# Scan of a hybrid SSD trunk: the diagonal outputs of two pairs of heads in every second period

**Trace summary.** The page is one execution under the profiler, slowest core; times in us unless marked ns, Lnnn a source line. Parts: engine busy times, 40 slices in busy tenths (PEclk is TensorE's granted clock), DMA queues, the critical chain, the costliest instruction groups (busy, mean ns, idle before and its releaser), DMA issues.

```text
span 1144.0 us, 14656 instructions
## 1 busy us (share of the span) xinstructions
PE 1136.2 (99%) x5724; PEld 953.3 (83%) x5724; DVE 682.9 (60%) x783; ACT 522.4 (46%) x613; POOL 33.8 (3%) x91
## 2 busy tenths in 40 slices
PE   9999999999999999999999999999999999999998
PEld 8888888888888898888888888899888888888886
DVE  5778778888754855665565312497665555552124
ACT  5667676767433643434444211475434344342213
POOL 6000001010000000000000000000000000000000
PEclk9999999999999999999999999999999999999999
DMA  8234344443232323232332332512232322323221
GB/s 273 75 131 143 116 128 129 129 129 129 74 111 74 111 97 113 86 110 81 102 101 82 111 111 92 184 38 74 93 109 76 109 92 91 110 77 116 102 74 74
DMA packets 85390, 121.74 MB, mean 106 GB/s; under 512 B 4215, under 2 KB 71391, under 8 KB 85344
## 3 DMA queue, kind: packets, MB, share of 16 engines
q1 hardware_dynamic: 85162, 121.02, 31.7%
q10 hardware_dynamic: 182, 0.07, 0.0%
HBM read 118.92 MB, written 2.16 MB: 106 GB/s over the span
## 4 chain that ended last, share of the span: by engine, by line
PE 99%; DVE 0%; issue 0%; POOL 0%; DVEq 0%; ACT 0%; POOLq 0%
PE bank L1001 28%; PE bank L300 18%; PE bank L301 18%; PE bank L302 18%; PE bank L505 6%; PE bank L782 2%; PE bank L791 1%; PE bank L422 1%; PE bank L741 1%; PE bank L714 1%; PE bank L1175 1%; PE bank L769 0%; PE bank L1190 0%; PE bank L1191 0%; PE bank L1192 0%; PE bank L445 0%
## 5 line engine op out<-in xcount | busy, mean ns | idle before, releaser
L300 PE MATMUL bank<-h_hi,w_hi 128*128 128x512 f32 x928 | 364.3, 393 | 0.0
L302 PE MATMUL bank<-h_hi,w_lo 128*128 128x512 f32 x928 | 361.4, 389 | 0.0
L301 PE MATMUL bank<-h_lo,w_hi 128*128 128x512 f32 x928 | 361.1, 389 | 0.0
L270 DVE TENSOR_TENSOR w_lo<-raw,w_hi 128x2048 fp32r<-128x2048 f32 x90 | 206.2, 2291 | 216.8 <-ACT w_hi L265 216.8
L524 DVE SCALAR_TENSOR_TENSOR tmp<-bank,par,tmp 128x511 f32<-128x511 f32 (+2 forms) x248 | 184.8, 747 | 134.7 <-ACT tmp L515 121.8
L265 ACT ACTIVATE w_hi<-raw 128x2048 fp32r<-128x2048 f32 x90 | 171.5, 1905 | 152.3 <-PE bank L1001 152.3
L300 PEld LDWEIGHTS bank<-h_hi,w_hi 128*128 128x128 f32 x928 | 174.3, 188 | 37.3 <-issue 1.6
L302 PEld LDWEIGHTS bank<-h_hi,w_lo 128*128 128x128 f32 x928 | 174.2, 188 | 36.5
L301 PEld LDWEIGHTS bank<-h_lo,w_hi 128*128 128x128 f32 x928 | 174.3, 188 | 36.2 <-issue 0.7
L515 ACT ACTIVATE tmp<-bank,par 128x512 f32<-128x512 f32 x112 | 86.3, 775 | 228.9 <-PE bank L302 208.6
L1001 PE MATMUL bank<-w_hi,act_hi 128*128 128x512 f32 x348 | 107.2, 389 | 0.0
(11 more groups left out here) (192 smaller groups left out, 1020.1 us busy)
## 6 DMA issues: line engine op xcount, KB each, us to landing
raw<-in_ffn_w_up SPq DMA_DIRECT2D x44, 1024.0 KB, 5.0
raw<-in_ffn_w_down SPq DMA_DIRECT2D x22, 1024.0 KB, 4.8
raw<-in_ssd_w_in SPq DMA_DIRECT2D x19, 1024.0 KB, 5.3
decay<-ac_dram SPq DMA_DIRECT2D x16, 512.0 KB, 4.6
raw<-in_ssd_w_out SPq DMA_DIRECT2D x8, 1024.0 KB, 4.9
from_start<-ac_dram SPq DMA_DIRECT2D x32, 128.0 KB, 4.4
xres<-in_x SPq DMA_DIRECT2D x4, 512.0 KB, 5.5
result<-xres SPq DMA_DIRECT2D x3, 512.0 KB, 2.6
```

What stands on the lines that cost most here:

```text
L270: dve.tensor_tensor(lo[:], raw[n % 2][:], hi[:].bitcast(F32), ALU.subtract).then_inc(lo_ready, 1)
L300: pe.matmul(dst, wh, xh, start=first, stop=False, **kw)
L301: pe.matmul(dst, wh, xl, start=False, stop=False, **kw)
L302: return pe.matmul(dst, wl, xh, start=False, stop=last, **kw)
```

**Timings so far.**

| | before |
|---|---|
| median of 3 runs | 1145.79 us |
| profiled execution, its time | 1145.68 us |
| its span | 1144.0 us |
| PE / DVE / ACT busy | 99% / 60% / 46% |
| granted TensorE clock, mean | 0.999 |
| PE / DVE / ACT busy in the window 80 to 300 us (the scan), of 220 | 220.00 / 180.37 / 154.16 us |
| chain that ended last | PE 99% |
| decay rows from DRAM, 512 KB, issue to landing (median) | 4.6 us |

**Computes.**

```python
xbc = silu(causal_depthwise_conv(xbc, conv_w, conv_b))
xdt = xf * dtc[..., None]
decay = segsum_decay(a_cum)                      # exp of masked differences
y_diag = einsum('bcgls,bcgrls,bcsgrp->bclgrp', cb, decay, xdt)
...
y_off = einsum('bclgn,bcgrpn,bcgrl->bclgrp', cc, prev, exp(a_cum))
y = y_diag + y_off + d_skip[:, None] * xh
y = y * silu(z)
y = y * rsqrt(mean(y * y, group) + EPS) * norm_w
return y @ w_out
```

**Modification.** In the first 14 periods the diagonal outputs of an even period are put off to the odd period behind it, where both pairs' products run one after the other (yd of the even pair, then of the odd pair). The odd pair's goes into the gate's bank after the gate was read. Gate, xdt and the scaled off-diagonal output get second buffers, placed in the tiles pre_b and post_b; the two norm weights that lay in these are loaded after the scan. DVE finishes the odd pair first, then does the next difference, then finishes the even pair. ScalarE squares both pairs in the next even period. The last two periods stay as they were.

```diff
--- before.py
+++ after.py
@@ -149,6 +149,9 @@
             heads_in = sb("heads_in", [P, 3, HEADS], scope=scope)
             neg_a = sb("neg_a", [P, HEADS], scope=scope)
             d_pair = sb("d_pair", [P, IB], scope=scope)
+            gates = [gate[:, :], pre_b[:, 0:T]]
+            xdts = [xdt[:, :], post_b[:, 32:32 + T]]
+            y_offs = [tmp[:, 3, :], pre_b[:, T:2 * T]]
             fold = sb("fold", [P, HEADS], scope=scope)
         mixer.close()
         with ExitStack() as scope:
@@ -211,7 +214,7 @@
         x_tok_mm, xdt_ready, xde_ready = sem("x_tok_mm"), sem("xdt_ready"), sem("xde_ready")
         diff_ready, relu_ready, exp_ready, m_ready = sem("diff_ready"), sem("relu_ready"), sem("exp_ready"), sem("m_ready")
         fs_ready, yo_mm, yd_mm, gate_ready = sem("fs_ready"), sem("yo_mm"), sem("yd_mm"), sem("gate_ready")
-        y_step, y_done = sem("y_step"), sem("y_done")
+        yo_taken, yd_taken, y_added, y_done = sem("yo_taken"), sem("yd_taken"), sem("y_added"), sem("y_done")
         ysq_ready, ysq_added, sum_mm = sem("ysq_ready"), sem("ysq_added"), sem("sum_mm")
         grms_ready, gs_ready = sem("grms_ready"), sem("gs_ready")
         yn_ready, y_hi_ready, y_ready = sem("yn_ready"), sem("y_hi_ready"), sem("y_ready")
@@ -690,7 +693,7 @@
 
         def start_load(sp, p):
             if p >= 2:
-                sp.wait_ge(y_step, 3 * (p - 2) + 1)
+                sp.wait_ge(yo_taken, p - 1)
             for h in range(2):
                 sp.dma_start(from_start[h * HD:(h + 1) * HD, p % 2, :],
                              ac_dram[2 * p + h:2 * p + h + 1, :].to_broadcast([HD, T])).then_inc(fs_in[p % 2], 16)
@@ -741,10 +744,20 @@
                 mm = pe.transpose(bank[:, TOK_BANK, cs(c)], xbc[:, p, cs(c)], ident[:])
             mm.then_inc(x_tok_mm, 1)
 
+        PAIRED = IB - 2
+
+        def yd_bank(p):
+            return Z_BANK if p % 2 and p < PAIRED else YD_BANK
+
+        def y_place(p):
+            return p if p >= PAIRED else p - 1 if p % 2 else p + 1
+
         def z_pe(pe, p):
             n = S_Z + 2 * (p // 2)
             if p % 2 == 0:
                 pe.wait_ge(lo_ready, n + 1)
+                if p:
+                    pe.wait_ge(yd_taken, y_place(p - 1) + 1)
             if p:
                 pe.wait_ge(gate_ready, p)
             block_product(pe, bank[:, Z_BANK, :], n % 2, p % 2).then_inc(z_done, 1)
@@ -775,27 +788,38 @@
             if p % QPG == 0:
                 pe.wait_ge(off_ready, 3 * (p // QPG + 1))
             if p:
-                pe.wait_ge(y_step, 3 * (p - 1) + 1)
+                pe.wait_ge(yo_taken, p)
             for c in range(1, NCH):
                 froms = [i for i, (a, b) in enumerate(OFF) if b == c]
                 for i in froms:
                     mm = pe.matmul(bank[:, YO_BANK, cs(c)], xde[:, i, :], cb_off[p // QPG % 2][:, i, :],
                                    start=i == froms[0], stop=i == froms[-1])
             mm.then_inc(yo_mm, 1)
+
+        def yd_pe(pe, p):
             pe.wait_ge(xdt_ready, p + 1)
             pe.wait_ge(m_ready, p + 1)
-            if p:
-                pe.wait_ge(y_step, 3 * (p - 1) + 2)
+            if yd_bank(p) == Z_BANK:
+                pe.wait_ge(gate_ready, p + 1)
+            elif p == IB - 1:
+                pe.wait_ge(yd_taken, y_place(p - 1) + 1)
+            elif p:
+                pe.wait_ge(yd_taken, y_place(p - 2) + 1)
             for c in range(NCH):
                 for h in range(2):
-                    mm = pe.matmul(bank[h * HD:(h + 1) * HD, YD_BANK, cs(c)],
-                                   xdt[:, c * P + h * HD:c * P + (h + 1) * HD], decay[:, p % 2, h, cs(c)],
+                    mm = pe.matmul(bank[h * HD:(h + 1) * HD, yd_bank(p), cs(c)],
+                                   xdts[p % 2][:, c * P + h * HD:c * P + (h + 1) * HD], decay[:, p % 2, h, cs(c)],
                                    start=True, stop=True)
             mm.then_inc(yd_mm, 1)
 
         def scan_pe(pe, k):
             z_pe(pe, k)
             y_pe(pe, k)
+            if k >= PAIRED:
+                yd_pe(pe, k)
+            elif k % 2:
+                yd_pe(pe, k - 1)
+                yd_pe(pe, k)
             if k + 1 < IB:
                 x_tok_pe(pe, k + 1)
             if k % QPG == 0 and k:
@@ -828,12 +852,12 @@
 
         def gate_act(act, p):
             act.wait_ge(z_done, p + 1)
-            if p:
-                act.wait_ge(y_done, p)
-            act.activation(gate[:, :], bank[:, Z_BANK, :], ACT.Silu).then_inc(gate_ready, 1)
+            if p >= 2:
+                act.wait_ge(y_done, y_place(p - 2) + 1)
+            act.activation(gates[p % 2], bank[:, Z_BANK, :], ACT.Silu).then_inc(gate_ready, 1)
 
         def square_act(act, p):
-            act.wait_ge(y_done, p + 1)
+            act.wait_ge(y_done, y_place(p) + 1)
             if p % QPG == 0:
                 if p:
                     act.wait_ge(sum_mm, p // QPG)
@@ -868,10 +892,12 @@
             n = S_X + 2 + k
             if k and k + 1 < IB:
                 tap_act(act, X0 + k + 1)
-            if k:
-                square_act(act, k - 1)
+            if k and k % 2 == 0:
+                square_act(act, k - 2)
             if k % 2 == 0:
                 split_hi(act, n, 0, (blk_done, X0 + k + 2))
+            if k and (k % 2 == 0 or k > PAIRED):
+                square_act(act, k - 1)
             if k + 1 < IB:
                 silu_act(act, X0 + k + 1)
             gate_act(act, k)
@@ -908,9 +934,9 @@
             heads = slice(2 * p, 2 * p + 2)
             tok = bank[:, TOK_BANK, :].rearrange("p (c h d) -> p c h d", h=2, d=HD)
             dve.wait_ge(x_tok_mm, p + 1)
-            if p:
-                dve.wait_ge(yd_mm, p)
-            dve.tensor_tensor(xdt[:, :].rearrange("p (c h d) -> p c h d", h=2, d=HD), tok,
+            if p >= 2:
+                dve.wait_ge(yd_mm, p - 1)
+            dve.tensor_tensor(xdts[p % 2].rearrange("p (c h d) -> p c h d", h=2, d=HD), tok,
                               dt[:, :, heads].unsqueeze(3).to_broadcast([P, NCH, 2, HD]),
                               ALU.mult).then_inc(xdt_ready, 1)
             if p:
@@ -926,18 +952,22 @@
         def y_off_dve(dve, p):
             dve.wait_ge(fs_ready, p + 1)
             dve.wait_ge(yo_mm, p + 1)
-            dve.tensor_tensor(tmp[:, 3, P:], bank[:, YO_BANK, P:], from_start[:, p % 2, P:],
-                              ALU.mult).then_inc(y_step, 1)
+            dve.tensor_tensor(y_offs[p % 2][:, P:], bank[:, YO_BANK, P:], from_start[:, p % 2, P:],
+                              ALU.mult).then_inc(yo_taken, 1)
 
         def y_dve(dve, p):
+            at = y_place(p) + 1
             dve.wait_ge(yd_mm, p + 1)
-            dve.scalar_tensor_tensor(tmp[:, 2, :], xbc[:, p, :], d_pair[:, p:p + 1], bank[:, YD_BANK, :],
-                                     ALU.mult, ALU.add).then_inc(y_step, 1)
-            dve.wait_ge(y_step, 3 * p + 2)
-            dve.tensor_tensor(tmp[:, 2, P:], tmp[:, 2, P:], tmp[:, 3, P:], ALU.add).then_inc(y_step, 1)
-            dve.wait_ge(y_step, 3 * p + 3)
+            if at > 1:
+                dve.wait_ge(y_done, at - 1)
+            dve.scalar_tensor_tensor(tmp[:, 2, :], xbc[:, p, :], d_pair[:, p:p + 1], bank[:, yd_bank(p), :],
+                                     ALU.mult, ALU.add).then_inc(yd_taken, 1)
+            dve.wait_ge(yd_taken, at)
+            dve.wait_ge(yo_taken, p + 1)
+            dve.tensor_tensor(tmp[:, 2, P:], tmp[:, 2, P:], y_offs[p % 2][:, P:], ALU.add).then_inc(y_added, 1)
+            dve.wait_ge(y_added, at)
             dve.wait_ge(gate_ready, p + 1)
-            dve.tensor_tensor(xbc[:, p, :], tmp[:, 2, :], gate[:, :], ALU.mult).then_inc(y_done, 1)
+            dve.tensor_tensor(xbc[:, p, :], tmp[:, 2, :], gates[p % 2], ALU.mult).then_inc(y_done, 1)
 
         def grr_dve(dve, g, chunks):
             dve.wait_ge(grms_ready, g + 1)
@@ -963,7 +993,7 @@
                 taps_dve(dve, X0 + k + 1)
             if k % 2 == 0:
                 split_lo(dve, n)
-            if k + 1 < IB:
+            if k + 1 < IB and (k % 2 == 0 or k > PAIRED):
                 diff_dve(dve, k + 1)
             if q == 2 and 0 < g < G - 1:
                 grr_dve(dve, g - 1, [2, 3])
@@ -972,7 +1002,12 @@
             y_off_dve(dve, k)
             if k % 2 == 1 and k + 1 < IB:
                 split_lo(dve, n)
-            y_dve(dve, k)
+            if k >= PAIRED:
+                y_dve(dve, k)
+            elif k % 2:
+                y_dve(dve, k)
+                diff_dve(dve, k + 1)
+                y_dve(dve, k - 1)
             if k + 1 < IB:
                 x_dt_dve(dve, k + 1)
                 mask_dve(dve, k + 1)
@@ -1054,7 +1089,7 @@
         def out_open_pe(pe):
             pe.wait_ge(gate_ready, IB)
             out_chunk(pe, 0, 2)
-            pe.wait_ge(y_step, 3 * IB - 1)
+            pe.wait_ge(yd_taken, IB)
             out_chunk(pe, 0, 3)
             sums_pe(pe, G - 1)
```

(11 more changed lines are left out.)

**Predicted.** TensorE was taken to bound the kernel where the change acts. Rarer tile visits gain 1.2 to 2.3 us, waits on DVE cost 7 us over seven odd periods: net plus 5 us, 1150.5 us, range 1143.8 to 1154.5.

**After the run.** Run time went up by 1.8%.

The changed kernel takes 1166.46 us (median of 5 runs, 1163.87 to 1169.36) against 1145.79 us: ratio 1.018, 95% interval 1.0168 to 1.0191. The change costs 20.7 us; the forecast was a cost of about 5.

What follows compares the result with a forecast made beforehand.

Steps and rivals of the forecast that it cites:

- DVE's burst of two outputs: In odd periods DVE does two head pairs' outputs; waits reaching TensorE were put at 7 us over seven odd periods.
- 1.36 us of slack: Before the next even period's x block: the split ended at 230.29, the block could start at 231.65.
- periods without reciprocals: Periods with no reciprocals in DVE's burst: forecast to wait 0.4 to 1.3 us, against 2.1 us with two.
- The second output in the burst: One more output on DVE ahead of the split the x block needs: 1.98 us of the 3.5 us added.
- The gain: On TensorE, seven fewer visits to the 64-column tiles, each saving 0.17 to 0.33 us: 1.2 to 2.3 us.
- The alternative: DVE and ScalarE have more slack in most periods, no wait reaches TensorE: 1143.5 us; chance of faster 0.13.

**Why the prediction was wrong.**

**The side was right, the size was not.** The forecast was 1150.5 us (1143.8 to 1154.5), slower by about 5 us: DVE's burst of two outputs would make its split of the weight slab (the low part, which the x block's product needs) late. Measured: 1166.46 us, 20.7 us slower.

**The main cause is the late decay difference.** In the changed kernel the rows for the next even pair can be loaded only after the even pair's postponed diagonal product has freed the one buffer, and DVE takes their difference only after the odd pair's output. So ScalarE's relu and exponentials stand right in front of its taps, squares, the slab's high part and a table load, a chain with no idle time (in period 10 from 232.59 to 241.89 us) that ends with the silu of the next x block, which TensorE's transposes wait for. In period 8 DVE's taps, which the silu needs too, were ready 1.79 us before it, and ScalarE was not; its relu started 8.1 us after the off-diagonal product of period 7, in the kernel before 2.5 us after it. TensorE waited 10.8 us for silu in all, in seven even periods; before it never did. With a third buffer that lets these differences be early again (for all even pairs but one), and all else as changed, the kernel took 1149.63 us instead of 1166.46: 16.8 us less, or 16.3 of the 20.7 by the kernel before timed beside it. With the diagonal products in their own periods, moving only loads and differences back took it from 1165.62 to 1151.71 us.

**The step that failed: one engine's chain was followed.** The wait of the transposes on silu was put at nothing, and it is the largest, 10.8 us in seven even periods. For a period with two reciprocals in DVE's burst the forecast added ahead of the split one more output (1.98 us), the difference (1.2 us) and 0.3 us for the rows, 3.5 us against 1.36 us of slack: a 2.1 us wait. On DVE that sum holds: counted from period 9's off-diagonal product, the split of period 10 ended 3.3 us later than before (at 241.01 + 2.43 = 243.44 us; the 0.3 us for the rows are not seen there). TensorE waited 2.16 us, but 1.17 of them already stood at the transposes, for silu, and only 0.99 at the x block, for the split. But then the forecast said that periods without reciprocals should wait only 0.4 to 1.3 us. They have a smaller DVE chain, yet ScalarE's from relu to silu is as long or longer (8.7 us in periods 2 and 10, 9.5 in 4 and 8), and it was not added up. There TensorE waited 1.1 to 1.2 us in periods 2 and 14 and 2.3 to 2.5 in 4, 8 and 12. All waits of the seven even periods make 13.8 us; the forecast had 7. Against before, the pairs of periods (1, 2) and (3, 4) lost 1.1 and 2.6 us, (7, 8) and (11, 12) 4.0 us each, the two with reciprocals 2.4 and 2.3, and (13, 14) about 1.2, after 0.8 us that were only moved there from period 0.

**Two follow-on costs were missing.** In periods 4, 8 and 12 the last squares of a group, which now stand behind one more square and the slab's high part on the same late ScalarE, made GpSimd's addition and then TensorE's sum late, by 1.0 us in all. That addition took 2.86 us instead of 1.29 (in period 8 it began while DVE's slab split ran), and DVE's difference behind the split 2.29 instead of 1.22. The Trainium skill, SBUF — State Buffer, "Who interferes with whom", says that a DVE instruction with two SBUF inputs and a GpSimd instruction that reads SBUF exclude each other; the two stretched rows agree. And in periods 8 and 12 TensorE's granted clock fell (to 0.62 over 212 to 215 us), after waits of 1.99 and 0.33 us. In period 4 the same waits, 2.11 and 0.34 us, left it at 1.00. The pair of periods with period 4 lost 2.6 us and those with 8 and 12 lost 4.0, so the lower clock cost an estimated 1.4 us each, 2.7 us in all. Waits and clock together are 16.5 of the 18.1 us by which the profiled spans differ.

**The second output in the burst was over-blamed.** Cut to 32 columns, it gave nothing: 1166.86 us, since DVE then stood 1.29 us for the exponentials instead. Once the difference is early, something is left: the third-buffer kernel is still 4.3 us over before. Its pairs (5, 6) and (9, 10), those with reciprocals, lose 1.2 us each, and the low part of the slab makes TensorE wait there 1.9 us in all. The one even period whose difference was left late waits 1.2 us for silu. That the second output makes these 1.9 us fits the order of DVE's work but was not shown: no run cut it with the difference early, and the second buffers and the later squares are still in.

**The gain was sized about right where it can be read.** The forecast had 0.17 to 0.33 us for each saved visit to the 64-column tiles; its upper end is not worked out there. In periods 3 and 4, where the third-buffer kernel does not wait, they last 28.31 us against 28.60: 0.29 us, an estimated 2 us for seven. This rests on one pair of periods. In periods 1 and 2 the same kernel gained nothing (29.97 against 29.94 us): there DVE's split took 2.71 us and ended at 113.68, and the x block's product started 0.72 us after its transposes instead of 0.41. No run has the grouping alone, so the gain over all seven is not shown.

**The alternative** (enough slack everywhere that no wait reaches TensorE, 1143.5 us) failed for the same reason as the size: slack was read on DVE, and none was looked for on ScalarE.

**What stays open.** The place of the norm weights' loads was never put back by itself, nor were the squares. Nor was the second output shortened with the difference early. The kernel with each diagonal product in its own period and early differences puts all three, with the second buffers, at 6.4 us together; the waits that the profile lists there are 3.7 us.

**What to carry to other kernels.**

When work is postponed, list every buffer that it keeps, and follow the next use of each through all engines to the waits of the bottleneck, not only along the engine that got more work. On an engine with a fixed order, a late input delays everything queued behind it: 16 to 17 us came from one operation of 1.2 us and the load in front of it taken later, while removing 1.4 us of extra work from each burst gained nothing. And when work moves from one period to the next, count deadlines from the event that starts the chain; the deadline that I took to move by 1.02 us, with each diagonal product back in its own period, had moved by 0.2.

**What the runs showed that was not expected.**

- The changed kernel's runs spread over 5.5 us, those of before over 1.0. The spread follows the mean granted clock: spans of 1162.1, 1164.7 and 1167.6 us at 0.996, 0.995 and 0.993. After short waits in otherwise full work the clock fell in some periods and not in others. In the profiled run it fell after period 8's waits of 1.99 and 0.33 us, but not after period 4's of 2.11 and 0.34, nor after period 6's of 1.23 and 0.98. With each pair's diagonal product in its own period and the differences late it fell in periods 4, 8 and 12, and with the short output in 6, 10 and 12. What decides it these runs do not show.
- A table switch on ScalarE held it 1.29 us from load to next activation (239.97 to 241.26), right behind a square. The Trainium skill, ScalarE: Activation LUTs, "What ACT_TABLE_LOAD costs", gives 1.283 us for the load and 1.38 us more for a drain, 2.66 us in all; here only the load's part is seen.
